# State-space stage without zero fills or GpSimd work, with another order of loads, of ScalarE's tasks and of TensorE's products

## The edit

- The block-diagonal spreads no longer write 64 partitions over zeros: they write all 128 with a per-partition scale of 0 or 1 (`half_sel`), so GpSimd fills nothing. The phases are computed by VectorE in the table's own memory. VectorE also takes four of the sixteen copies of transposed B powers.
- `blocks` is loaded in two halves, B before the first ada tile and C behind w_in. The first three feed-forward tiles are loaded in among the late ada tiles.
- ScalarE makes the tables later and spreads B earlier; TensorE does all four first ada tiles first, moves the transpositions of powers 2 and 3 behind the first projections, and reorders v, y, taps and ada products. Half of the first w_out tile is split before the third gelu. `states` has four buffers instead of two.
- In both SwiGLUs the first quarter of the next up tile is split ahead of the gate (ScalarE's silu, VectorE's product).

```diff
-    tiles += [("ada", t, WCOLS, 4 + i % 3) for i, t in enumerate(ADA_BATCHES[2])]
+    mixed = [("ada", t, WCOLS, 4 + i % 3) for i, t in enumerate(ADA_BATCHES[2])]
...
-    return tiles + [(w, i, c, m % SLOTS) for m, (w, i, c) in enumerate(late)]
+    late = [(w, i, c, m % SLOTS) for m, (w, i, c) in enumerate(late)]
+    for at, m in ((0, 0), (4, 1), (7, 2)):
+        mixed.insert(at, late[m])
+    return tiles + mixed + late[3:]
...
             for n, (w, i, c, slot) in enumerate(TILES):
                 taken = [m for m in range(n) if SLOT[m] == slot]
...
                 sp.dma_start(tile(n, 0, c), a[w][i, :, 0:c]).then_inc(S(f"tile_loaded{slot}"), 16)
-                if n == 0:
-                    sp.wait_ge(S("c_zeroed"), 1)
-                    sp.dma_start(blocks, a["blocks"]).then_inc(S("blocks_loaded"), 16)
                 if n == AT["w_in", 1]:
+                    sp.dma_start(blocks[:, 2048:4096], a["blocks"][:, 2048:4096]).then_inc(S("c_loaded"), 16)
                     sp.dma_start(routerW[:, :], a["router"]).then_inc(S("router_loaded"), 16)
...
-            def spread(k, dst):
-
-                act.wait_ge(S("c_zeroed"), 1)
+
+            squares("mix0", cols(x, 0, D), cols(xn, 0, D), "x_loaded", 16, then=lambda: compact(b_raw, 0, "b_loaded"))
...
+            def spread(k, dst, runs):
+
+                act.wait_ge(S("half_sel"), 2)
                 act.wait_ge(S("built"), k + 1)
-                for g in range(2):
-                    h = slice(STATES * g, STATES * (g + 1))
-                    act.activation(dst[h, :].rearrange("p (q s) -> p q s", s=2 * GC)[:, :, g * GC:(g + 1) * GC],
-                                   power[k % 2][h, :].rearrange("p (q s) -> p q s", s=GC),
-                                   ACT.Copy).then_inc(S("spread"), 1)
...
+                for o, n, sign in runs:
+                    for g in range(2):
+                        act.activation(cols(dst, 2 * o, 2 * n).rearrange("p (q s) -> p q s", s=2 * GC)[:, :, g * GC:(g + 1) * GC],
+                                       cols(power[k % 2], o, n).rearrange("p (q s) -> p q s", s=GC),
+                                       ACT.Copy, scale=cols(half_sel, sign + g)).then_inc(S("spread"), 1)
+
+            def spread_b(j):
+
+                spread(j, wide_b[j], ((0, HALF_W, 0), (HALF_W, HALF_W, 2)) if j == 0 else ((0, 2 * HALF_W, 0),))
...
+            spread_b(0)
+            spread_b(1)
+            ada_rows(0, 6)
             turned_power(0)
-            spread(1, wide_b[1])
-            act.wait_ge(S("phase_abs"), 1)
-            act.wait_ge(S("turned"), 4)
-            act.wait_ge(S("half_pi"), 1)
-            act.activation(cos_tab, phase_c, ACT.Sin, scale=-TWO_PI, bias=half_pi).then_inc(S("table"), 1)
-            ada_rows(0, 6)
             act.wait_ge(S("mcol0"), 1)
             modulate("mix0", 0, A_SHM, hT)
+            spread_b(2)
             turned_power(1)
-            act.wait_ge(S("small"), 2)
-            act.activation(sin_tab, phase_s, ACT.Sin, scale=TWO_PI).then_inc(S("table"), 1)
-            for j in range(2, STRIDE):
-                spread(j, wide_b[j])
-                turned_power(j)
-            act.activation(cols(b_wide, 1024, 1024), cols(b_wide, 1024, 1024), ACT.Copy, scale=-1.0
-                           ).then_inc(S("b_negated"), 1)
...
+            spread_b(3)
+            compact(c_small, 2048, "c_loaded")
+            turned_power(2)
+            turned_power(3)
+            u_out(0)
             spread_c(1)
+            act.wait_ge(S("phase"), 1)
+            act.activation(cos_tab, sin_tab, ACT.Abs).then_inc(S("phase_abs"), 1)
             spread_c(2)
-            u_out(0)
+            act.wait_ge(S("phase_abs"), 1)
+            act.wait_ge(S("half_pi"), 1)
+            act.activation(cos_tab, cos_tab, ACT.Sin, scale=-TWO_PI, bias=half_pi).then_inc(S("table"), 1)
             spread_c(3)
+            u_out(1)
+            act.activation(sin_tab, sin_tab, ACT.Sin, scale=TWO_PI).then_inc(S("table"), 1)
             spread_c(4)
-            u_out(1)
             for h in range(2):
-                act.wait_ge(S("spread"), 4 * STRIDE)
+                act.wait_ge(S("spread"), SPREADS)
                 act.wait_ge(S("taps_in"), h + 1)
...
-            split(Q_OUT, AT["w_out", 0], 4)
+            gelu(0)
+            gelu(1)
+            act.wait_ge(S("v"), SLABS)
+            split(Q_OUT, AT["w_out", 0], 2)
+            gelu(2)
+            split(Q_OUT, AT["w_out", 0], 4, first=2)
+            ada_rows(1, 7)
+            act.wait_ge(S("states"), SLABS)
+            for m in range(SLABS - 1):
+                gelu_hi(m)
+            gelu(SLABS - 1)
+            gelu_hi(SLABS - 1)
+
...
                 for g in range(groups):
                     if 3 <= g + 2 < groups:
-                        part("gu", g + 2)
+                        part("gu", g + 2, 1, 4)
                     if g + 1 < groups:
                         part("dn", g)
+                    if g + 3 < groups:
+                        part("gu", g + 3, 0, 1)
...
-            link(pool.memset(b_wide, 0.0))
-            pool.memset(c_wide[:, 2048:5 * 2048], 0.0).then_inc(S("c_zeroed"), 1)
...
-            link(pool.tensor_scalar(leap_turns, turns, float(STRIDE), None, ALU.mult))
-            link(pool.tensor_scalar(mag, leap_turns, MAGIC, MAGIC, ALU.add, ALU.subtract))
-            link(pool.tensor_tensor(leap_turns, leap_turns, mag, ALU.subtract))
-            by_leap = lambda ap: ap.rearrange("p (q n) -> p q n", n=LEAPS)
-            link(pool.tensor_tensor(by_leap(phase_s), leap_turns.unsqueeze(2).broadcast_to([P, PAIRS, LEAPS]),
-                                    cols(cons, C_STEP, LEAPS).unsqueeze(1).broadcast_to([P, PAIRS, LEAPS]), ALU.mult))
-            link(pool.tensor_scalar(phase_c, phase_s, MAGIC, MAGIC, ALU.add, ALU.subtract))
-            pool.tensor_tensor(phase_s, phase_s, phase_c, ALU.subtract).then_inc(S("phase"), 1)
...
+            dve.reduce_sum(cols(half_sel, 0, 2), ident.rearrange("p (g n) -> p g n", g=2), AX.X).then_inc(S("half_sel"), 1)
+            dve.wait_ge(S("half_sel"), 1)
+            dve.tensor_scalar(cols(half_sel, 2, 2), cols(half_sel, 0, 2), -1.0, None, ALU.mult).then_inc(S("half_sel"), 1)
...
+            def turned_power(j):
+
+                for c in range(2):
+                    dve.wait_ge(S("b_turned"), 4 * j + 2 * c + 2)
+                    dve.tensor_copy(cols(bbT[j][c], BANK, BANK), bank(power_bank(j, c, 1))).then_inc(S("bbT_dve"), 1)
...
-            dve.wait_ge(S("spread"), 4)
+            dve.wait_ge(S("spread"), spread_done(1))
             advanced(power[1], power[0], lam_re, lam_im)
+
+            link(dve.tensor_scalar(leap_turns, turns, float(STRIDE), None, ALU.mult))
+            whole_turns(mag, leap_turns, 1.0)
+            link(dve.tensor_tensor(leap_turns, leap_turns, mag, ALU.subtract))
+            by_leap = lambda ap: ap.rearrange("p (q n) -> p q n", n=LEAPS)
+            link(dve.tensor_tensor(by_leap(sin_tab), leap_turns.unsqueeze(2).broadcast_to([P, PAIRS, LEAPS]),
+                                   cols(cons, C_STEP, LEAPS).unsqueeze(1).broadcast_to([P, PAIRS, LEAPS]), ALU.mult))
+            dve.wait_ge(S("turned"), 4)
+            link(dve.tensor_scalar(cos_tab, sin_tab, MAGIC, MAGIC, ALU.add, ALU.subtract))
+            dve.tensor_tensor(sin_tab, sin_tab, cos_tab, ALU.subtract).then_inc(S("phase"), 1)
+            turned_power(2)
+            turned_power(3)
             dve.wait_ge(S("small"), 4)
...
-                    link(dve.memset(c_wide[:, 0:2048].rearrange("p (i n) -> p i n", n=LEAPS)[:, :, 0:1], 0.0))
-                if m >= 2:
-                    dve.wait_ge(S("y_ssm"), m - 1)
+                    for two in (b_wide, cols(c_wide, 0, 2048)):
+                        link(dve.memset(two.rearrange("p (i n) -> p i n", n=LEAPS)[:, :, 0:1], 0.0))
...
+            split(Q_OUT, AT["w_out", 0], 1, last=False)
+            dve.wait_ge(S("y_ssm"), 2)
+            split(Q_OUT, AT["w_out", 0], 2, first=1, last=False)
...
-            split(Q_OUT, AT["w_out", 0], 4)
+            split(Q_OUT, AT["w_out", 0], 4, first=2)
...
-            ada(0, 6, 0, 1)
+            ada(0, 6, 0, 1, 2, 3)
...
+            ada_turn(0, 5)
             turn_power(0)
-            ada(0, 6, 2, 3)
-            ada_turn(0, 5)
-            for j in range(1, STRIDE):
-                turn_power(j)
+            turn_power(1)
...
             project(0)
+            turn_power(2)
             project(1)
-            pe.wait_ge(S("bbT_out"), 4 * STRIDE)
+            turn_power(3)
+            pe.wait_ge(S("bbT_act"), 12)
+            pe.wait_ge(S("bbT_dve"), 4)
             ada(1, 7, 4)
             v(0)
             project(2)
+            project(3)
             ada(1, 7, 5)
-            project(3)
-            ada(1, 7, 6)
+            v(1)
             tap_products(0)
             tap_products(1)
-            v(1)
+            ada(1, 7, 6)
             project(4)
+            project(5)
```

(149 more changed lines are left out.)

5 lines of the change are left out of this document (removed).

## What the kernel has to compute

```python
ada = einsum('bd,lde->lbe', silu(c), ada_w) + ada_b[:, None, :]
for i in range(2):
    sh_m, sc_m, g_m, sh_f, sc_f, g_f = split(ada[i], 6)
    h = rmsnorm(x, mix_pre[i]) * (1 + sc_m) + sh_m
    y = s5_mixer(h) if i == 0 else attention(h)
    x = x + g_m * rmsnorm(y, mix_post[i])
    h = rmsnorm(x, ffn_pre[i]) * (1 + sc_f) + sh_f
    y = swiglu(h) if i == 0 else moe_swiglu(h)      # 8 experts, top 2, width 3584
    x = x + g_f * rmsnorm(y, ffn_post[i])

def s5_mixer(h):                                    # 64 groups x 64 states x 16 channels
    u = h @ w_in
    lam = exp(a * delta);  bb = (lam - 1) / a * b   # complex
    st[t] = lam * st[t-1] + bb @ u[t]
    y = gelu(real(c @ st) + d_skip * u)
    z = y @ w_out
    return z[:, :D] * sigmoid(z[:, D:])
```

## Where the time went without the edit

| what | before |
|---|---|
| time of the profiled execution / its span | 1706.49 us / 1704.6 us |
| busy TensorE, VectorE, ScalarE, GpSimd | 1577.2, 1246.4, 985.9, 93.2 us |
| 0 to 50 us: TensorE, VectorE, ScalarE, GpSimd busy | 7.93, 42.89, 14.06, 26.47 us |
| 0 to 50 us: five VectorE operations on 128x32 that lasted over 2 us while GpSimd ran | 5.02, 3.59, 4.38, 2.32, 4.36 us |
| 50 to 100 us: TensorE, VectorE, ScalarE busy | 38.27, 31.59, 33.02 us |
| 250 to 300 us: TensorE busy | 41.45 us |
| 700 to 1100 us (expert loop): TensorE, VectorE, ScalarE busy | 396.50, 351.39, 290.13 us |
| SyncE waits for GpSimd's fill of the ring before the load of `blocks` | 6.9 us |

### One profiled run, no edit

How to read it: one execution, slowest core, us unless ns; L and a number is a source line. 1 busy time by engine, 2 the same in 40 slices (tenths; PEclk the granted TensorE clock), 3 DMA queues, 4 the chain that set the end, 5 groups by cost and what they waited for, 6 DMA issues and landing times.

```text
span 1704.6 us, 24163 instructions
## 1 busy us (share of the span) xinstructions
PE 1577.2 (93%) x8374; PEld 1203.2 (71%) x8374; DVE 1246.4 (73%) x1616; ACT 985.9 (58%) x1281; POOL 93.2 (5%) x44
## 2 busy tenths in 40 slices
PE   1598888999999969999999999999999999999997
PEld 0465656888666457777777777777777777777775
DVE  8664435544433158888888888888888888888887
ACT  2710525444322136776776776776776776776774
POOL 6000000000000001001001001001001001001000
PEclk8699899999998979999999999999999999999998
DMA  9258479445542527897887887887887897887860
GB/s 383 99 186 310 160 327 385 166 168 201 189 182 99 247 99 270 341 370 293 351 356 293 368 340 294 368 347 295 359 368 299 334 369 298 338 364 318 344 247 25
DMA packets 33873, 475.25 MB, mean 279 GB/s; under 512 B 4000, under 2 KB 4128, under 8 KB 4896
## 3 DMA queue, kind: packets, MB, share of 16 engines
q1 hardware_dynamic: 33824, 474.57, 69.9%
HBM read 473.51 MB, written 1.05 MB: 278 GB/s over the span
## 4 chain that ended last, share of the span: by engine, by line
PE 89%; DVE 5%; ACT 3%; issue 2%; DMA 1%; SPq 0%; ACTq 0%; DVEq 0%
PE psum L1449 24%; PE psum L1451 23%; PE psum L1450 23%; PE psum L1852 2%; PE psum L1415 2%; PE psum L1503 2%; PE psum L1640 2%; PE psum L1819 2%; PE psum L1690 1%; DVE hT L1367 1%; PE psum L1710 1%; PE psum L1874 1%; PE psum L1541 1%; DMA ring<-in_ffn_gu 1%; PE psum L1559 1%
## 5 line engine op out<-in xcount | busy, mean ns | idle before, releaser
L1035 DVE TENSOR_TENSOR w_lo<-ring,w_hi 128x1024 fp32r<-128x1024 f32 x738 | 878.9, 1242 | 151.9 <-ACT w_hi L537 129.8
L537 ACT ACTIVATE w_hi<-ring 128x1024 fp32r<-128x1024 f32 x754 | 762.4, 1064 | 171.6 <-PE psum L1451 160.2
L1449 PE MATMUL psum<-w_hi,xe_hi 128*128 128x512 f32 x896 | 368.0, 411 | 13.0 <-DVE w_lo L1035 6.8
L1450 PE MATMUL psum<-w_hi,xe_lo 128*128 128x512 f32 x896 | 355.1, 396 | 0.0
L1451 PE MATMUL psum<-w_lo,xe_hi 128*128 128x512 f32 x896 | 355.0, 396 | 0.0
L1449 PEld LDWEIGHTS psum<-w_hi,xe_hi 128*128 128x128 f32 x896 | 168.8, 188 | 90.4 <-DVE w_lo L1035 46.2
L1451 PEld LDWEIGHTS psum<-w_lo,xe_hi 128*128 128x128 f32 x896 | 168.9, 189 | 40.6
L1450 PEld LDWEIGHTS psum<-w_hi,xe_lo 128*128 128x128 f32 x896 | 169.1, 189 | 35.1
L1449 PE MATMUL psum<-w_hi,e_hi 128*128 128x512 f32 x448 | 185.6, 414 | 0.0
L607 ACT ACTIVATE work<-psum 128x256 f32<-128x256 f32 x134 | 50.4, 384 | 232.2 <-PE psum L1451 232.2
L1451 PE MATMUL psum<-w_lo,e_hi 128*128 128x512 f32 x448 | 177.7, 397 | 0.0
(11 more groups left out here) (328 smaller groups left out, 1482.2 us busy)
## 6 DMA issues: line engine op xcount, KB each, us to landing
ring<-in_e_gu SPq DMA_DIRECT2D x112, 2048.0 KB, 9.1
ring<-in_e_dn SPq DMA_DIRECT2D x56, 2048.0 KB, 7.8
ring<-in_ada SPq DMA_DIRECT2D x28, 2048.0 KB, 8.7
ring<-in_ffn_gu SPq DMA_DIRECT2D x11, 2048.0 KB, 13.1
ring<-in_ffn_dn SPq DMA_DIRECT2D x5, 2048.0 KB, 7.9
ring<-in_w_out SPq DMA_DIRECT2D x4, 2048.0 KB, 8.7
ring<-in_w_in SPq DMA_DIRECT2D x2, 2048.0 KB, 15.2
ring<-in_wo SPq DMA_DIRECT2D x2, 2048.0 KB, 10.9
```

The lines of the kernel that those rows point to most:

```text
L537: act.activation(w_hi[qn % 4][:, :], tile(n, i * QUARTER, QUARTER), ACT.Copy).then_inc(S("w_hi"), 1)
L1035: ins = dve.tensor_tensor(w_lo[qn % 4][:, :], tile(n, i * QUARTER, QUARTER), w_hi[qn % 4][:, :], ALU.subtract)
L1449: pe.matmul(dst, hi, w_hi[qn % 4][:, o:o + BANK], start=first, stop=False)
L1450: pe.matmul(dst, lo, w_hi[qn % 4][:, o:o + BANK], start=False, stop=False)
```

## Timing with the edit

Change in run time: +0.36%.

| | before | after |
|---|---|---|
| median time | 1706.52 us (1700.67 to 1709.43, 9 runs) | 1712.07 us (1706.77 to 1717.02, 9 runs) |
| ratio after / before | | 1.0036, 95% interval 1.0019 to 1.0053 |
| span of the profiled execution | 1704.6 us | 1708.1 us |

Slower by 0.4%, where 2% faster was forecast. Up to the expert loop the profiled execution went nearly as forecast. VectorE's timeline of the kernel after, against the earlier trace rows: start, length, line, operation.

A forecast was written before the change was run, and what follows sets the result against it. TensorE was taken to set the end almost everywhere, so gains come only where it idles: 22 (opening) + 9 (feed-forward entry) + 2 (loops) = 33 us, 1706 - 33 = 1673 us, 8 times in 10 between 1655 and 1692 us.

The forecast's parts named there:

- the expert and dense loops: Both SwiGLU loops: splitting a quarter ahead of the gate hides a handover under 1 us in few places; 2 us off.
- Opening: First 80 us, where TensorE stands idle: of 32 us won at the projection, 22 us kept at the output product's start.
- VectorE's tiny operations stretch only while GpSimd works: Opening: five VectorE operations sum to 19.7 us beside GpSimd's work; about 18 us go once GpSimd is silent.
- The projection: Opening: first projection, begun at 79.81 us before, estimated at 48 us, when w_in and the modulated input are there.
- the second `v` batch: Opening: it will wait, as VectorE must still build the four C powers before the first slab; no separate size.
- Feed-forward entry: Dense feed-forward start: first tile issued behind the first w_out tile is there in time; 9 us off.
- TensorE's 396.5 busy us of 400: Expert loop: TensorE was busy 396.5 of 400 us, so the change hardly pays there.
- The rival named for a slower kernel: State-space stage's gain eaten, early quarter delays some 120 gates by 0.2 us, 24 us; about 1721 us; slower 0.03.
- the sum's parts outside the expert loop: The opening's 22 us at the output product and the feed-forward entry's 9 us.

## Looking back

### Why the prediction failed: the engines had to fetch their loop's code again

The forecast was 1673 us, in a range from 1655 to 1692 us; 1712.07 us came. Its direction was wrong. The term of the sum that failed is the one for the expert and dense loops, "2 us off": it assumed that the expert loop, whose order changes only by one early quarter (the first quarter of the next up tile, split ahead of the gate), could cost no more than before. Measured in the profiled executions, seven items of that loop took 955.3 instead of 915.6 us, 39.7 us more.

**The main cause, shown.** The change lengthened ScalarE's expert loop by 11 instructions and moved it by 8, and moved VectorE's by 14. Since then both engines fetch code again at each of the seven returns to the loop's top. ScalarE stood idle for 5.8 us each time (40.8 us in all); VectorE, once ScalarE was no longer late, for 5.2 to 6.4 us. TensorE waited for their splits, 40.2 us instead of 6.8 us, and after each such idle its granted clock stood at half for 3.4 to 6.8 us, 44.4 us in all, where the kernel before has none.

The place of the loops was changed by itself. Waits on a count long reached do nothing but take up code; with such waits added ahead of the loops, so that ScalarE's loop lay 16 and VectorE's 32 instructions further on, the same changed kernel took 1663.05 us, 49.0 us less, and its instruction packets (those of the queue that loads code) fell from 90 to 16. Moving ScalarE's alone brought 1691.39 us. The kernel before, its order untouched but ScalarE's code laid out as in the changed kernel, took 1748.04 us, 41.1 us more than its own 1706.96 us. The stalls of the two engines overlap: ScalarE's cost 41.1 us by themselves in that kernel, VectorE's 32.3 us (1710.07 against 1677.81 us, with the early quarter taken back and VectorE's loop moved or not), both together 49.0 us.

The Trainium skill, "Runtime: NRT & Kernel Launch", section "Instruction fetch mechanics", says that a taken branch whose target is outside the current two-page window forces a fetch of the target before execution goes on. The runs agree in this: the idle stands right after the branch back, with ten packets at each return. The same section gives 16 KiB blocks of 256 instructions, by which a shift of 128 would have changed the place in a block. The runs speak for smaller ones on these two engines: their packets are of about 8 KB, and moving ScalarE's loop by 128 instructions left its stall (1712.46 us), where 16 had removed it.

**Opening, forecast 22 us at the first output product.** Right, at 21.6 us in the profiled execution (160.96 instead of 182.55 us). In three more profiled executions with this opening (both loops moved, the early quarter taken back with VectorE's loop moved, ScalarE's loop moved by 128) that product began at 166.46, 161.95 and 165.76 us, so 22 us is the upper end of what they show. The step that VectorE's tiny operations stretch only while GpSimd works held: 4.38 us became 0.19 us. The projection began at 48.55 us, forecast 48, and the second `v` batch waited 6.22 us for VectorE, as was feared.

**Feed-forward entry, forecast 9 us.** Right: from the output product to the feed-forward product it is 74.1 us instead of 83.7 us, 9.6 us less, with the first tile issued at 164.97 instead of 240.72 us. The chain to this product now runs over the last adaptive tile, for which TensorE waited 7.85 us.

**Early quarter, forecast 2 us.** The mechanism, a handover of under 1 us that is hidden, was right and the size was not: it is hidden at 11 places of each item and not in a few. TensorE's 396.5 busy us of 400 were read as hardly any room, but busy time counted matmuls that are stretched by such a handover (0.50 instead of 0.40 us). Without stalls the quarter was worth 14.8 us (1677.81 against 1663.05 us), about 2.3 us in each item.

**The rival named for a slower kernel** was that the new order eats all the gain of the state-space stage, and that the early quarter delays each gate by 0.2 us in 120 groups. It gave 1721 us. That is near what was measured by luck, as both reasons were wrong: the gain of that stage was there, and without the code stalls the early quarter shortens each item.

With both stalls away the kernel took 1663.05 us, inside the range; the sum's parts outside the expert loop, 31 us, are confirmed by the 28.7 us that the changed kernel gained with the early quarter taken back and VectorE's loop moved (1706.56 against 1677.81 us). That the whole then comes near the forecast is partly luck, as the early quarter brought 14.8 us and not 2.

**Open.** Which start and length within the blocks cause a stall was not mapped; two shifts were tried for ScalarE, one for VectorE. That a loop moved by 128 keeps its stall was not tried on VectorE. The profiled executions of the changed kernel and its variants reach item 0's combine anywhere from 613.3 to 623.7 us, which blurs comparisons of single stages, though not the items' lengths. Most of it goes with TensorE's granted clock, whose mean over the first 613 us was 0.94 in the two that came there at 613.3 and 614.2 us, 0.93 in the one at 617.5 us and 0.92 in the three at 621.7 us or later. Why it differs between them was not found.

### What to carry to other kernels

A change to straight-line code far ahead of a loop can slow the loop: on an engine whose loop body is long (here 252 to 274 instructions), look after every edit at the page's instruction packets and at idle marked "issue" on the first operation of the body. If packets keep coming with each return, shift the loop by a few satisfied waits placed where the engine idles, and only then judge the change. Count in that such a stall costs more than its own length, as TensorE's clock was at half for up to 6.8 us behind it. And a TensorE that is 99% busy may still have room: compare how many matmuls it finishes in a stretch, not how busy it is.

### What the runs showed of the hardware that was not expected

- The same work in the same order cost 41.1 us more by the place and length of one engine's loop, 5.9 us at each of seven returns. Extra packets came in two sets, 38 with ScalarE's stall alone and 37 with VectorE's alone, and 75 with both.
- TensorE's granted clock fell to half right after an idle of some 6 us in a stretch where it had worked almost without a break at full clock, and stayed there for 6.8 us; its matmuls then start 0.43 instead of 0.23 us apart. Items of 136.5 us became 128.6 us with the stalls away, 7.9 us less, where TensorE's waits for splits account for 5.5 us ((40.2 - 2.0) / 7); the rest is for the most part the clock, by estimate.
- The label of a code stall can mislead. In the changed kernel with the early quarter taken back and VectorE's loop not moved, 5.35 us of VectorE's idle are put down to ScalarE's `w_hi`, although ScalarE had split the first quarter by 743.7 us and VectorE began only at 747.41 us.
- The dead time next to GpSimd's work was larger than the arithmetic: five operations that take 0.9 us alone took 19.7 us.
